# Hybrid FoX and NSA layer on 8 cores: five of eight k-chunks of the adaLN product on VectorE, h on ScalarE, and other orders

## Chip, cores and metric

One Trainium2 chip, 8 cores, each with its own copy of the program and its own 64 of the 512 tokens. There is no exchange between cores. The metric is device time in microseconds of the slowest core; the lower the better.

## What is computed

All in float32, for d_model 1024 and 512 tokens (shortened):

```
shift, scale, gate = split(silu(c) @ w_ada + b_ada, 3)
h = rms_norm(x, g_pre) * (1 + scale) + shift
fq, fk, fv, ff, fz, nq, kc, vc, ks, vs, kw, vw, ng, nz = split(h @ w_in)
o_fox = attention with a forget gate, 8 heads, keys fk, values fv
o_nsa = sigmoid(ng) weighted sum of compressed (kc, vc), selected (ks, vs)
        and window (kw, vw) attention, 8 heads, queries rope(nq)
y = concat(o_fox * silu(fz), o_nsa * silu(nz)) @ w_out
out = x + gate * rms_norm(y, g_post)
```

## The kernel before

**Layout.** d_model stands on the partitions in 8 chunks of 128 (KD = 8). Each core computes h for all 512 tokens, since keys and values of all tokens are needed, and queries and outputs for its own 64. To keep float32 precision at the fast matmul rate, a product of h and a weight is three fp32r products (mm3, lines 894 to 896): hi x hi, hi x lo, lo x hi. ScalarE writes w_hi (high, line 396), GpSimd the rest w_lo (low, line 351); h is cut into h_hi (ScalarE, line 409) and h_lo (VectorE, line 617), the latter from a 32-bit h in h32 (VectorE, line 614).

**Weights** stream through a ring of 11 slots of 512 KB (raw). UNITS gives the order: for each chunk c two tiles of w_ada and one of w_in's first six column tiles (w6), then wq, w2nd, w1k, w1v, fv, gate, wz, wo. SP issues unit n when the unit 11 places earlier is released; smaller inputs (x_own, rope tables, masks and so on) are issued between units.

**Opening.** Squares of x are summed over partitions by TensorE, VectorE writes the variance per token (line 592), GpSimd the roots (line 344), TensorE spreads them over partitions (spread_roots, line 909). keep_awake are products nobody reads.

**The w6 stage.** For each chunk c, TensorE multiplies silu(c) by the two w_ada tiles (ada(c), line 918): eight k-chunks of 128x256 in four column groups of 32, accumulated in ADA_BANK. VectorE copies the result (ada_copy, line 587), TensorE transposes it to columns (columns(c), line 939), VectorE sums the four groups and forms shift and amul (modulation(c), lines 604 to 608). VectorE's pass c is modulation(c), cut_h(c), normalise(c+1), ada_copy(c+1). TensorE's chunk c is 18 products with ada(c+2) after the third group of three and columns(c+2) after the sixth; own_sums and own_spread (chunks 3 and 4) give the own tokens' variance and its root. All of it is written out by hand in each engine's queue, and an engine runs its queue in order.

**After it.** TensorE computes the NSA gate columns (line 1036), then q of own tokens from wq (own_tokens, line 1043), then w2nd (values, two fox key tiles) with q transposes and the compression's hidden layer between its k-chunks. VectorE converts the masks, then rotates keys and writes the compression's input B (line 283). ScalarE's queue is: copies for rotations, gates (it waits for ng_ready), high(8) to high(11), scaled q.

**Attention.** 12 instances, s = 0 to 11, the first 8 of NSA. At each s TensorE runs scores, transposes(s-1), for s < 8 fox_values(s) (12 fv products) and values(s-1), the product of probabilities and values (line 1240). pT, which values reads, has two buffers.

The lines on which the order hangs:

```
for c in range(KD):                      # VectorE
    modulation(c)
    cut_h(c)
    if c + 1 < KD:
        normalise(c + 1)
        ada_copy(c + 1)
```

Of the kernel before, what the change touches and what calls it, by code (L numbers as in the profile page):

```python
# [17 lines left out]
F32 = mybir.dt.float32  # L18
# [6 lines left out]
P = 128  # L25
# [51 lines left out]
NRAW = 11  # L77

# [21 lines left out]
def core_program(nc, d):  # L100

    with ExitStack() as ctx:
# [66 lines left out]
        with ExitStack() as early:  # L169
            xT = sb("xT", [P, KD, SEQ], F32, early)  # L170
            rstd = sb("rstd", [P, SEQ], F32, early)
            rstd_own = sb("rstd_own", [P, OWN], F32, early)
# [28 lines left out]
        with ExitStack() as ffs:  # L201
# [15 lines left out]
        ada_ready, ada_copied, col_ready, mod_done, xn_done, xo_done = (sem(n) for n in (  # L217
            "ada_ready", "ada_copied", "col_ready", "mod_done", "xn_done", "xo_done"))
# [28 lines left out]
        dve_own, pool_own = sem("dve_own"), sem("pool_own")  # L247
# [43 lines left out]
        def _(sp):  # L291
            for i, (k0, k1) in enumerate(XPARTS):
                sp.dma_start(xT[:, k0:k1, :], d["xT"][:, k0:k1, 0:SEQ]).then_inc(x_in[i], 16)
            for n, u in enumerate(UNITS):
# [5 lines left out]
                if u == ("w6", 2):  # L300

                    sp.wait_ge(var_done, NT)
                    sp.dma_start(x_own[:, :, :], d["xT"][:, :, SEQ:XW]).then_inc(xo_in, 16)
                if u == ("w6", 5):
# [3 lines left out]
                if u == ("w6", 6):  # L308
# [5 lines left out]
                if u == ("wq", 4):  # L314
# [11 lines left out]
        def _(pool):  # L326
            def link(ins):

                link.n += 1
                ins.then_inc(pool_own, 1)  # L330
                pool.wait_ge(pool_own, link.n)
            link.n = 0

# [6 lines left out]

            pool.wait_ge(fills_done, 2)
            link(pool.tensor_tensor(rstd_col[:, 0:NT], ones[:, 0:NT], mhalf[:, 0:NT], ALU.pow))
            pool.wait_ge(var_done, NT)
            pool.tensor_tensor(rstd_col[:, 0:NT], var[:, 0:NT], mhalf[:, 0:NT], ALU.pow).then_inc(root_done, 1)
# [14 lines left out]
            for n in range(5):  # L359
                low(n)  # L360
# [3 lines left out]
            for n in range(5, KD):  # L364
                low(n)
# [14 lines left out]
        def _(act):  # L380
# [17 lines left out]
            def own_high(c):  # L398
                act.wait_ge(xo_done, 1)
                act.activation(h_own[:, c, :], x_own[:, c, :], ACT.Identity, bias=shift[:, c:c + 1], scale=amul[:, c:c + 1])\  # L400
                   .then_inc(own_done, 1)

            act.wait_ge(xn_done, 1)
            act.activation(rstd[:, :], RSTD_BANK[:, :], ACT.Copy).then_inc(rstd_done, 1)
            for c in range(KD):
# [5 lines left out]
                if c == 3:  # L411
# [3 lines left out]
                elif c == 5:  # L415
                    act.wait_ge(rstd_ready, 2)
                    act.activation(rstd_own[:, :], OWN_RSTD, ACT.Copy).then_inc(rstd_done, 1)
                elif c >= 6:
                    for k in range(4 * (c - 6), 4 * (c - 5)):
# [1065 lines left out]
```

## Time and profile before

| what | value |
|---|---|
| time, median of 3 runs | 174.69 us (173.46 to 175.31) |
| profiled execution | 174.12 us |
| its span on the slowest core | 172.3 us (cores 170.5 to 172.3) |
| granted TensorE clock, cores | 0.982 to 1.000 |
| TensorE matmul busy | 161.8 us, 94% |
| VectorE, ScalarE, GpSimd busy | 87.4, 68.3, 49.0 us |
| HBM traffic | 39.8 MB, 230 GB/s over the span |

The span runs from the first to the last instruction of the slowest core; 1.8 us of the execution's time lie around it. Busy times of different engines overlap. A busy TensorE says that matmuls were in flight. The end of the w6 stage is at 65.1 us, the start of w2nd at 73.0, the instances run from about 104 to 158, and the output projection closes the kernel.

### The profile page before, as it was taken

Reading aid. Unit: us, or ns where it says so; the run is one execution under the profiler, and the core shown is the slowest. Engines: PE = TensorE matmul, PEld = TensorE weight load, DVE = VectorE, ACT = ScalarE, POOL = GpSimd, SP = SyncE. Lnnn points to the kernel's source line nnn. Section 1 sums busy time; section 2 is a strip of 40 time slices with the busy share of each in tenths; the row PEclk is TensorE's granted clock in tenths of the full one; section 3 lists DMA queues with packets and bytes.
Section 4 is the critical chain, followed back from the end, with each engine's and each line's share of the span. In section 5 each row is a group of like instructions: output and inputs, shape, how many; then the busy total and the mean of one; then the engine's idle time right before and its main releaser. Section 6 shows DMA issues by size and latency. Waiting matters only on the chain.

```text
span 172.3 us, 3192 instructions; the slowest of 8 cores (170.5 to 172.3 us)
## 1 busy us (share of the span) xinstructions
PE 161.8 (94%) x1239; PEld 117.5 (68%) x1239; DVE 87.4 (51%) x185; ACT 68.3 (40%) x138; POOL 49.0 (28%) x44
## 2 busy tenths in 40 slices
PE   6789899999999999969999999999999999999990
PEld 6665666666766886458899887777777765546650
DVE  0342854755446409999710035995783476015412
ACT  3140531443126458513431253469655332235020
POOL 5002444331524203779933060333232000000001
PEclk9999999999999999999999999999999999999998
DMA  4999999999999998899467295033752999993001
GB/s 70 246 321 318 340 312 349 290 301 309 327 332 335 322 318 270 246 302 283 159 165 251 25 306 169 0 124 126 297 167 92 326 282 286 332 353 127 4 0 61
DMA packets 15135, 39.83 MB, mean 231 GB/s; under 512 B 3088, under 2 KB 3600, under 8 KB 15120
## 3 DMA queue, kind: packets, MB, share of 16 engines
q1 hardware_dynamic: 14832, 39.51, 72.5%
q8 instruction: 10, 0.16, 0.5%
q10 hardware_dynamic: 288, 0.11, 0.4%
q14 instruction: 5, 0.04, 0.1%
HBM read 39.35 MB, written 0.26 MB: 230 GB/s over the span
## 4 chain that ended last, share of the span: by engine, by line
PE 45%; issue 25%; DMA 15%; DVE 6%; SPq 5%; POOL 1%; ACT 1%; POOLq 0%; ACTq 0%
DMA selm_raw<-in_selm 9%; PE bank L894 9%; PE bank L896 8%; PE bank L895 8%; DMA xT<-in_xT 5%; SPq L299 3%; PE bank L918 3%; PE bank L1086 2%; PE bank L1004 2%; PE bank L1000 2%; PE bank L1221 2%; PE bank L1009 2%; PE bank L1195 2%; DVE B L283 2%; PE bank L1240 1%
## 5 line engine op out<-in xcount | busy, mean ns | idle before, releaser
L351 POOL TENSOR_TENSOR w_lo<-raw,w_hi 128x768 fp32r<-128x768 f32 (+2 forms) x24 | 36.1, 1511 | 54.8 <-ACT w_hi L396 54.7
L894 PE MATMUL bank<-w_hi,h_hi 128*128 128x264 f32 (+1 forms) x64 | 23.1, 360 | 1.6 <-DVE B L283 1.6
L894 PE MATMUL bank<-h_hi,w_hi 128*128 128x512 f32 x52 | 21.7, 417 | 0.0
L895 PE MATMUL bank<-w_lo,h_hi 128*128 128x264 f32 (+1 forms) x64 | 21.6, 337 | 0.0
L896 PE MATMUL bank<-w_hi,h_lo 128*128 128x264 f32 (+1 forms) x64 | 21.5, 336 | 0.0
L396 ACT ACTIVATE w_hi<-raw 128x768 fp32r<-128x768 f32 (+2 forms) x24 | 16.8, 699 | 11.0 <-DMA raw<-in_w 5.5
L896 PE MATMUL bank<-h_hi,w_lo 128*128 128x512 f32 x52 | 20.4, 393 | 0.0
L895 PE MATMUL bank<-h_lo,w_hi 128*128 128x512 f32 x52 | 20.4, 392 | 0.0
L1043 PE MATMUL bank<-raw,h_own 128*64 128x512 f32 x64 | 15.3, 600 | 0.0
L894 PEld LDWEIGHTS bank<-w_hi,h_hi 128*128 128x128 f32 x64 | 12.0, 188 | 4.5 <-DVE B L283 1.8
L513 ACT ACTIVATE pT<-bank 128x512 f32<-128x512 f32 x12 | 7.2, 597 | 19.8 <-PE bank L1221 19.8
L409 ACT ACTIVATE h_hi<-xT,shift,amul 128x512 fp32r<-128x512 f32 x8 | 6.5, 817 | 17.1 <-DVE amul L608 17.1
L896 PEld LDWEIGHTS bank<-w_hi,h_lo 128*128 128x128 f32 x64 | 12.0, 188 | 1.3
L895 PEld LDWEIGHTS bank<-w_lo,h_hi 128*128 128x128 f32 x64 | 12.1, 189 | 1.0
L894 PEld LDWEIGHTS bank<-h_hi,w_hi 128*128 128x128 f32 x52 | 9.8, 188 | 3.5 <-issue 2.1
L946 PE MATMUL bank<-q_bd 128*128 128x128 f32 x56 | 10.5, 349 | 1.6 <-POOL q_bd L336 1.6
L896 PEld LDWEIGHTS bank<-h_hi,w_lo 128*128 128x128 f32 x52 | 9.8, 188 | 2.3
L376 POOL TENSOR_TENSOR rstd_o<-ssq,mhalf 128x1 f32<-128x1 f32 x1 | 0.6, 552 | 37.4 <-DVE ssq L882 37.4
L946 PEld LDWEIGHTS bank<-q_bd 128*128 128x128 f32 x56 | 9.2, 251 | 2.8 <-POOL q_bd L336 1.6
L895 PEld LDWEIGHTS bank<-h_lo,w_hi 128*128 128x128 f32 x52 | 9.8, 188 | 1.3
L783 DVE SCALAR_TENSOR_TENSOR gacc<-raw,silc,gacc 128x1024 f32<-128x1024 f32 x7 | 10.1, 1441 | 0.1
L918 PE MATMUL bank<-raw,silc 128*32 128x256 f32 x128 | 8.8, 386 | 0.0
(204 smaller groups left out, 260.4 us busy)
## 6 DMA issues: line engine op xcount, KB each, us to landing
raw<-in_ada SPq DMA_DIRECT2D x16, 512.0 KB, 13.2
raw<-in_wq SPq DMA_DIRECT2D x8, 512.0 KB, 15.6
raw<-in_gate SPq DMA_DIRECT2D x8, 512.0 KB, 3.9
raw<-in_wz SPq DMA_DIRECT2D x8, 512.0 KB, 7.2
raw<-in_wo SPq DMA_DIRECT2D x8, 512.0 KB, 8.8
raw<-in_w SPq DMA_DIRECT2D x8, 384.0 KB, 13.3
raw<-in_w2nd SPq DMA_DIRECT2D x8, 260.0 KB, 6.9
raw<-in_fv SPq DMA_DIRECT2D x8, 256.0 KB, 4.8
```

The lines of the kernel that those rows point to most:

```text
L299: sp.dma_start(raw[:, n % NRAW, 0:w], d[kind][i]).then_inc(raw_landed[n % NRAW], 16)
L351: pool.tensor_tensor(w_lo[:, s, 0:w], raw[:, UNIT[u] % NRAW, 0:w], w_hi[:, s, 0:w].bitcast(F32), ALU.subtract).then_inc(split_done, 1)
L396: act.activation(w_hi[:, n % NSPLIT, 0:w], raw[:, UNIT[u] % NRAW, 0:w], ACT.Copy).then_inc(hi_done, 1)
L409: act.activation(h_hi[:, c, :], xT[:, c, :], ACT.Identity, bias=shift[:, c:c + 1], scale=amul[:, c:c + 1])\
L513: act.activation(pT[:, s % 2, :], PT_BANK[:, :], ACT.Copy).then_inc(pt_copied, 1)
L783: dve.scalar_tensor_tensor(gacc[:, :], src, silc[:, 0, k:k + 1], gacc[:, :], ALU.mult, ALU.add)\
L894: pe.matmul(dst, l_hi, r_hi, start=start, stop=False)
L895: pe.matmul(dst, l_hi, r_lo, start=False, stop=False)
L896: return pe.matmul(dst, l_lo, r_hi, start=False, stop=stop)
L918: last = pe.matmul(ADA_BANK[32 * j:32 * j + 32, 0:2 * P], silc[:, 0, k:k + 1].to_broadcast([P, 32]), w[:, 256 * j:256 * j + 256], start=(h ...
L946: pe.matmul(AWAKE_BANK[:, 0:P], q_bd[:, 0, :], q_bd[:, 0, :], start=True, stop=True)
L1043: last = pe.matmul(dst[HD * h:HD * h + HD, :], h_own[:, k, :], w[:, 512 * h:512 * h + 512], start=(k == 0), stop=(k == KD - 1))
```

## The change

- **adaLN product.** For chunks 3 to 7 (C_ACC = 3) TensorE multiplies only k-chunks 0 to 2 (K_ACC = 3), each in a column group of its own; VectorE forms the silu(c)-weighted sum of k-chunks 3 to 7 elementwise in ada_acc (ada_sums: one tensor_scalar, four scalar_tensor_tensor, each 128x256), and a product with ones sums it over partitions in the fourth group. ScalarE copies ADA_BANK for these chunks.
- **h.** From chunk 2 on the 32-bit h is written by ScalarE instead of VectorE.
- **Own tokens.** VectorE sums the squares over the chunks first, so TensorE needs one product; own_sums and own_spread move to chunks 5 and 6; h_own is formed by three VectorE operations over all chunks after the last pass instead of eight ScalarE ones.
- **Gate columns** are taken inside the wq loop, one k-chunk at a time.
- **PV pairs.** At even s up to 8, values(s-2) and values(s-1) run together; at odd s none. The compressed product moves ahead of z_part(0).
- **Opening.** Roots and their spreads in two halves, the second half of product 0 between them; fewer keep_awake ahead of it.
- **Transfers and masks.** x_own, tables and small inputs, and the masks are issued later; the masks' conversion moves behind nk_low on VectorE.

The diff, cut to its core:

```diff
+C_ACC, K_ACC = 3, 3
...
-                if u == ("w6", 2):
+                if u == ("w6", 5):
...
-                if u == ("w6", 5):
+                if u == ("w6", 7):
...
-                if u == ("w6", 6):
+                if u == ("wq", 0):
...
-                if u == ("wq", 4):
+                if u == ("w2nd", 3):
                     sp.dma_start(mask_raw[:, :], d["mask"]).then_inc(mask_in, 16)
                     sp.dma_start(selm_raw[:, :, :], d["selm"]).then_inc(mask_in, 16)
...
             pool.wait_ge(fills_done, 2)
-            link(pool.tensor_tensor(rstd_col[:, 0:NT], ones[:, 0:NT], mhalf[:, 0:NT], ALU.pow))
-            pool.wait_ge(var_done, NT)
-            pool.tensor_tensor(rstd_col[:, 0:NT], var[:, 0:NT], mhalf[:, 0:NT], ALU.pow).then_inc(root_done, 1)
+            for m in (0, 2):
+                pool.wait_ge(var_done, m + 2)
+                pool.tensor_tensor(rstd_col[:, m:m + 2], var[:, m:m + 2], mhalf[:, m:m + 2], ALU.pow).then_inc(root_done, 1)
...
-            for n in range(5):
+            for n in range(7):
...
                 .then_inc(root_done, 1)
-            for n in range(5, KD):
-                low(n)
+            low(7)
...
-            act.wait_ge(xn_done, 1)
-            act.activation(rstd[:, :], RSTD_BANK[:, :], ACT.Copy).then_inc(rstd_done, 1)
...
-                if c == 3:
+                if c == 0:
+                    act.activation(rstd[:, :], RSTD_BANK[:, :], ACT.Copy).then_inc(rstd_done, 1)
+                if c >= 2:
+                    act.wait_ge(h_cut, c)
+                    act.activation(h32[:, :], xT[:, c, :], ACT.Identity, bias=shift[:, c:c + 1], scale=amul[:, c:c + 1])\
+                       .then_inc(h32_done, 1)
+                if c == 5:
...
-                elif c == 5:
-                    act.wait_ge(rstd_ready, 2)
-                    act.activation(rstd_own[:, :], OWN_RSTD, ACT.Copy).then_inc(rstd_done, 1)
-                elif c >= 6:
-                    for k in range(4 * (c - 6), 4 * (c - 5)):
-                        own_high(k)
+                if C_ACC <= c + 1 < KD:
+                    act.wait_ge(ada_ready, c + 2)
+                    act.activation(ada_sb[:, :], ADA_BANK[:, 0:2 * P], ACT.Copy).then_inc(ada_copied, 1)
...
+            act.wait_ge(own_done, 1)
...
+            def ada_sums(c):
+                if c >= C_ACC + 2:
+                    dve.wait_ge(ada_ready, c - 1)
+                acc = ada_acc[:, c % 2, :]
+                for k in range(K_ACC, KD):
+                    u = ("ada", 2 * c + k // 4)
+                    if k in (K_ACC, 4):
+                        dve.wait_ge(raw_landed[UNIT[u] % NRAW], landed(u))
+                    src = raw[:, UNIT[u] % NRAW, 256 * (k % 4):256 * (k % 4) + 256]
+                    if k == K_ACC:
+                        dve.tensor_scalar(acc, src, silc[:, 0, k:k + 1], None, ALU.mult).then_inc(ada_summed, 1)
+                        continue
+                    dve.wait_ge(ada_summed, (KD - K_ACC) * (c - C_ACC) + k - K_ACC)
+                    dve.scalar_tensor_tensor(acc, src, silc[:, 0, k:k + 1], acc, ALU.mult, ALU.add).then_inc(ada_summed, 1)
...
-                dve.tensor_scalar(h32[:, :], xT[:, c, :], amul[:, c:c + 1], shift[:, c:c + 1], ALU.mult, ALU.add).then_inc(h32_done, 1)
+                if c < 2:
+                    dve.tensor_scalar(h32[:, :], xT[:, c, :], amul[:, c:c + 1], shift[:, c:c + 1], ALU.mult, ALU.add)\
+                       .then_inc(h32_done, 1)
...
+            ada_copy(0)
             dve.wait_ge(rstd_ready, 1)
             dve.tensor_tensor(xT[:, 0, :], xT[:, 0, :], RSTD_BANK[:, :], ALU.mult).then_inc(xn_done, 1)
-            ada_copy(0)
...
                     normalise(c + 1)
-                    ada_copy(c + 1)
-                if c == 4:
+                    if c + 1 < C_ACC:
+                        ada_copy(c + 1)
+                if C_ACC <= c + 2 < KD:
+                    ada_sums(c + 2)
+                if c == 5:
+                    dve.wait_ge(osq_own, 1)
+                    dve.tensor_reduce(own_sq[:, :], sq_odd[:, 0, :].rearrange("p (k t) -> p t k", k=KD), AX_X, ALU.add)\
+                       .then_inc(osq_own, 1)
+                elif c == 6:
                     dve.wait_ge(var_ready, 2)
                     dve.tensor_scalar(var[0:OWN, NT:NT + 1], OWN_SUM, 1.0 / DM, EPS, ALU.mult, ALU.add).then_inc(var_done, 1)
-                elif c == 5:
-                    dve.wait_ge(xo_in, 16)
-                    dve.wait_ge(osq_own, 1)
-                    dve.wait_ge(rstd_done, 2)
-                    dve.tensor_tensor(x_own[:, :, :], x_own[:, :, :], rstd_own[:, :].unsqueeze(1).to_broadcast([P, KD, OWN]),
-                                      ALU.mult).then_inc(xo_done, 1)
+            dve.wait_ge(xo_in, 16)
+            dve.wait_ge(rstd_ready, 2)
+            link(dve.tensor_tensor(x_own[:, :, :], x_own[:, :, :], OWN_RSTD.unsqueeze(1).to_broadcast([P, KD, OWN]), ALU.mult))
+            link(dve.tensor_tensor(x_own[:, :, :], x_own[:, :, :], amul[:, :].unsqueeze(2).to_broadcast([P, KD, OWN]), ALU.mult))
+            dve.tensor_tensor(h_own[:, :, :], x_own[:, :, :], shift[:, :].unsqueeze(2).to_broadcast([P, KD, OWN]), ALU.add)\
+               .then_inc(own_done, 1)
...
-            dve.wait_ge(mask_in, 32)
-            for h in range(2):
-                dve.tensor_scalar(mask_n[HD * h:HD * h + HD, :], mask_raw[0:HD, :], -1.0, None, ALU.mult).then_inc(consts_done, 1)
-            dve.tensor_copy(mask_f[:, :], mask_raw[:, :]).then_inc(consts_done, 1)
-            dve.tensor_copy(selm_r[:, :, :], selm_raw[:, :, :]).then_inc(consts_done, 1)
-            dve.wait_ge(own_done, KD)
+            dve.wait_ge(own_done, 1)
...
+            dve.wait_ge(mask_in, 32)
+            for h in range(2):
+                dve.tensor_scalar(mask_n[HD * h:HD * h + HD, :], mask_raw[0:HD, :], -1.0, None, ALU.mult).then_inc(consts_done, 1)
...
-                ada_half(c, 0)
-                ada_half(c, 1).then_inc(ada_ready, 1)
+                if c < C_ACC:
+                    ada_half(c, 0)
+                    ada_half(c, 1).then_inc(ada_ready, 1)
+                    return
+                pe.wait_ge(ada_summed, (KD - K_ACC) * (c - C_ACC + 1))
+                w = wait_raw(("ada", 2 * c))
+                for k in range(K_ACC):
+                    pe.matmul(ADA_BANK[32 * k:32 * k + 32, 0:2 * P], silc[:, 0, k:k + 1].to_broadcast([P, 32]),
+                              w[:, 256 * k:256 * k + 256], start=True, stop=True)
+                pe.matmul(ADA_BANK[32 * K_ACC:32 * K_ACC + 32, 0:2 * P], ones[:, 0:32], ada_acc[:, c % 2, :],
+                          start=True, stop=True).then_inc(ada_ready, 1)
...
-                if c == 5:
+                if c == 7:
                     pe.wait_ge(var_done, NT + 1)
-                if c == 6:
-                    pe.wait_ge(rstd_done, 2)
...
-                pe.wait_ge(osq_own, 1)
-                pe.wait_ge(mod_done, 10)
-                for k in range(KD):
-                    last = pe.matmul(OWN_SUM, sq_odd[:, 0, k * OWN:k * OWN + OWN], ones[:, 0:1], start=(k == 0), stop=(k == KD - 1))
-                last.then_inc(var_ready, 1)
+                pe.wait_ge(osq_own, 2)
+                pe.wait_ge(mod_done, 14)
+                pe.matmul(OWN_SUM, own_sq[:, :], ones[:, 0:1], start=True, stop=True).then_inc(var_ready, 1)
...
-                pe.wait_ge(root_done, 2)
-                pe.wait_ge(mod_done, 12)
+                pe.wait_ge(root_done, 3)
+                pe.wait_ge(mod_done, 16)
...
-            keep_awake(4)
             pe.wait_ge(ident_in, 16)
             pe.wait_ge(silc_done, 1)
             ada_half(0, 0)
+            keep_awake(2)
             pe.wait_ge(root_done, 1)
-            spread_roots(range(NT)).then_inc(rstd_ready, 1)
+            spread_roots(range(2))
             ada_half(0, 1).then_inc(ada_ready, 1)
-            keep_awake(2)
+            pe.wait_ge(root_done, 2)
+            spread_roots(range(2, NT)).then_inc(rstd_ready, 1)
             columns(0)
             keep_awake(4)
...
-                    if c == 3 and i == 3:
+                    if c == 5 and i == 3:
                         own_sums()
-                    if c == 4 and i == 3:
+                    if c == 6 and i == 3:
                         own_spread()
                     if c + 2 < KD and i == 5:
                         columns(c + 2)
...
-            pe.wait_ge(own_done, KD)
-            pe.wait_ge(mod_done, 2 * KD)
-            pe.wait_ge(ng_in, 16)
-            for k in range(KD):
-                last = pe.matmul(NG_BANK[0:OWN, 0:3 * NSA_H], h_own[:, k, :], wng[:, k, :], start=(k == 0), stop=(k == KD - 1))
-            last.then_inc(ng_ready, 1)
+            def gate_columns(k):
+                return pe.matmul(NG_BANK[0:OWN, 0:3 * NSA_H], h_own[:, k, :], wng[:, k, :], start=(k == 0), stop=(k == KD - 1))
...
+            pe.wait_ge(own_done, 1)
+            pe.wait_ge(mod_done, 2 * KD)
+            pe.wait_ge(ng_in, 16)
             pe.wait_ge(ada_copied, KD)
             for k in range(KD):
+                last = gate_columns(k)
+                if k == KD - 1:
+                    last.then_inc(ng_ready, 1)
                 own_tokens("wq", k, Q_BANK, q_used)
...
                 if s == N_NSA:
+                    compressed_products()
                     z_part(0)
...
-                if s >= 1:
+                if s > N_NSA:
+                    values(s - 1)
+                elif s and s % 2 == 0:
+                    values(s - 2)
                     values(s - 1)
                 if s == N_NSA:
-                    compressed_products()
                     z_part(1)
```

## Rows read from the trace of the kernel before

**Rows 1.** The page: its first line, and busy time by engine.

```profile
span 172.3 us, 3192 instructions; the slowest of 8 cores (170.5 to 172.3 us)
PE 161.8 (94%) x1239; PEld 117.5 (68%) x1239; DVE 87.4 (51%) x185; ACT 68.3 (40%) x138; POOL 49.0 (28%) x44
```

**Rows 2.** Windows: stretch, its length, busy us (instructions) by engine, clock, DMA share, GB/s.

```profile
32.30:56.70 24.40, 24.40 (x169) 16.93 (x165) 13.11 (x32) 9.04 (x15) 9.51 (x6) 1.00 0.99 320
56.70:65.10 8.40, 8.40 (x40) 6.67 (x37) 2.30 (x6) 5.10 (x10) 0.92 (x2) 1.00 0.99 319
65.10:73.00 7.90, 7.90 (x49) 4.29 (x48) 7.68 (x13) 5.83 (x12) 4.24 (x4) 1.00 0.85 255
```

**Rows 3.** Chain that ended last: start, us, engine and line; half and whole adaLN product.

```profile
16.61 0.57 PE bank L918 x8
34.88 1.00 PE bank L918 x16
```

**Rows 4.** Timeline, VectorE, chunk 2: start, us, engine line, operation, names, idle before.

```profile
28.27 0.42 DVE L587 COPY ada_sb<-bank 128x256 f32<-128x256 f32 x1 [1.44 <-PE bank L918]
29.59 0.17 DVE L604 TENSOR_REDUCE ada_col<-bank 128x2 f32<-128x8 f32 x1 [0.89 <-PE bank L939]
29.92 0.27 DVE L608 TENSOR_SCALAR amul<-ada_col,bscale,vecT 128x1 f32<-128x1 f32 x1
30.22 0.55 DVE L614 TENSOR_SCALAR h<-xT,amul,shift 128x512 f32<-128x512 f32 x1
31.20 0.69 DVE L617 TENSOR_TENSOR h_lo<-h,h_hi 128x512 fp32r<-128x512 f32 x1 [0.43 <-ACT h_hi L409]
31.81 0.68 DVE L599 TENSOR_TENSOR xT<-xT,rstd 128x512 f32<-128x512 f32 x1
```

**Rows 5.** Timeline, ScalarE, chunks 2 and 3.

```profile
30.28 0.81 ACT L409 ACTIVATE h_hi<-xT,shift,amul 128x512 fp32r<-128x512 f32 x1 [3.40 <-DVE amul L608]
31.98 0.85 ACT L396 ACTIVATE w_hi<-raw 128x768 fp32r<-128x768 f32 x1 [0.89 <-DMA raw<-in_w]
```

**Rows 6.** Groups by line, VectorE: shapes, count, busy us, mean ns; a 256-wide operation.

```profile
L690 DVE SCALAR_TENSOR_TENSOR q_lo<-bank,q_hi 128x256 fp32r<-128x256 f32 x1 | 0.4, 414 | 0.0
```

**Rows 7.** Timeline, VectorE beside GpSimd, at two places.

```profile
18.84 1.82 POOL L351 TENSOR_TENSOR w_lo<-raw,w_hi 128x768 fp32r<-128x768 f32 x1 [3.45 <-ACT w_hi L396]
18.90 2.05 DVE L614 TENSOR_SCALAR h<-xT,amul,shift 128x512 f32<-128x512 f32 x1
...
114.88 1.30 POOL L351 TENSOR_TENSOR w_lo<-raw,w_hi 128x512 fp32r<-128x512 f32 x1 [3.49 <-ACT w_hi L396]
115.23 2.03 DVE L783 SCALAR_TENSOR_TENSOR gacc<-raw,silc,gacc 128x1024 f32<-128x1024 f32 x1
```

**Rows 8.** One tile, gacc: count, durations ns (min/median/max), first and last start, form.

```profile
L783 DVE SCALAR_TENSOR_TENSOR gacc<-raw,silc,gacc x7: 1248/1285/2027, 113.3 to 140.1; 128x1024 f32<-128x1024 f32 x7
```

**Rows 9.** Timeline of all engines between the w6 stage and w2nd.

```profile
64.60 1.79 DVE L652 TENSOR_SCALAR mask_n<-mask_raw 64x512 f32<-64x512 f32 x2 [5.32 <-DMA selm_raw<-in_selm]
68.27 0.38 ACT L438 ACTIVATE gates<-bank 64x12 f32<-64x12 f32 x2
69.88 2.61 ACT L396 ACTIVATE w_hi<-raw 128x520 fp32r<-128x520 f32 x4 [1.24 <-DMA raw<-in_w2nd]
70.59 5.06 POOL L351 TENSOR_TENSOR w_lo<-raw,w_hi 128x520 fp32r<-128x520 f32 x4 [0.93 <-ACT w_hi L396]
73.03 0.39 PE L894 MATMUL bank<-w_hi,h_hi 128*128 128x264 f32 x1
75.98 0.39 PE L894 MATMUL bank<-w_hi,h_hi 128*128 128x264 f32 x1 [1.59 <-DVE B L283]
```

**Rows 10.** Timeline, TensorE, values and the scores behind it, in one instance.

```profile
121.80 0.69 PE L1240 MATMUL bank<-vnf,pT 128*64 128x64 f32 x16
122.41 0.50 PE L1195 MATMUL bank<-nk_hi,q_hi 64*128 64x512 f32 x2
122.75 0.40 PE L1195 MATMUL bank<-nk_hi,q_lo 64*128 64x512 f32 x2
```

More of the change, by code:

```diff
@@ L171, in core_program @@
             rstd = sb("rstd", [P, SEQ], F32, early)
-            rstd_own = sb("rstd_own", [P, OWN], F32, early)
+            own_sq = sb("own_sq", [P, OWN], F32, early)
+            ada_acc = sb("ada_acc", [P, 2, 2 * P], F32, early)
             ada_sb = sb("ada_sb", [P, 2 * P], F32, early)
@@ L216, in core_program @@
         tanhc_done, silc_done = sem("tanhc_done"), sem("silc_done")
-        ada_ready, ada_copied, col_ready, mod_done, xn_done, xo_done = (sem(n) for n in (
-            "ada_ready", "ada_copied", "col_ready", "mod_done", "xn_done", "xo_done"))
+        ada_ready, ada_copied, col_ready, mod_done, xn_done, ada_summed = (sem(n) for n in (
+            "ada_ready", "ada_copied", "col_ready", "mod_done", "xn_done", "ada_summed"))
         h_hi_done, own_done, h32_done, h_cut = (sem(n) for n in ("h_hi_done", "own_done", "h32_done", "h_cut"))
@@ L246, in core_program @@
             "osq_done", "osum_ready", "ovar_done", "orstd_done", "omul_done", "o_done", "stored"))
-        dve_own, pool_own = sem("dve_own"), sem("pool_own")
+        dve_own = sem("dve_own")
         ident = kon[:, K_ID:K_ID + P]
@@ L326, in _ @@
         def _(pool):
[L327 to L332, printed above, removed]
             pool.memset(ones[:, :], 1.0).then_inc(fills_done, 1)
@@ L396, in high @@
                 act.activation(w_hi[:, n % NSPLIT, 0:w], raw[:, UNIT[u] % NRAW, 0:w], ACT.Copy).then_inc(hi_done, 1)
[L398 to L401, printed above, removed]
-            act.wait_ge(xn_done, 1)
-            act.activation(rstd[:, :], RSTD_BANK[:, :], ACT.Copy).then_inc(rstd_done, 1)
             for c in range(KD):
@@ L712, in _ @@
             nk_low(1)
+            dve.wait_ge(mask_in, 32)
+            for h in range(2):
+                dve.tensor_scalar(mask_n[HD * h:HD * h + HD, :], mask_raw[0:HD, :], -1.0, None, ALU.mult).then_inc(consts_done, 1)
+            dve.tensor_copy(mask_f[:, :], mask_raw[:, :]).then_inc(consts_done, 1)
+            dve.tensor_copy(selm_r[:, :, :], selm_raw[:, :, :]).then_inc(consts_done, 1)
             hid_dve(0)
```

## The prediction, made before the changed kernel was run

> **What bounds the kernel now.** I read the page first. TensorE is busy for 161.8 of 172.3 us [rows 1]; a change must take work from it or give it a wait. The windows come next: in the 24.4 us of chunks 2 to 5 and the 8.4 us of chunks 6 and 7 TensorE is busy all the time at the full clock, while VectorE has 13.11 and ScalarE 9.04 us of work in the first of them [rows 2]. That looks like room, but GpSimd has 9.51 us too, and what counts is VectorE's turn in order: what each pass waits for, and what it is late for. The timeline of VectorE, ScalarE and GpSimd has the lengths of one pass [rows 4, 5]. DMA is at 0.99 in both windows, so a faster TensorE could soon wait for weights; a slower one would not. The timeline after 65.1 us shows the only mid-kernel stall of TensorE: 1.59 us on VectorE's B, because VectorE sat until 64.60 waiting for the masks [rows 9].
>
> **TensorE's savings.** A whole adaLN product takes 1.00 us of its chain, half a one 0.57 [rows 3]. Products 3 to 7 become three products and one of the sum, in four column groups like a half: 5 x 0.43 = 2.15 us less. The own sums shrink from eight products to one, an estimate of 0.6 us. Chunks 6 and 7 hold nothing but their 36 products, 8.4 / 36 = 0.233 us each [rows 2], so 4.2 a chunk; with 0.6 for the short adaLN product and an estimated 0.3 for the columns and the change of kind a chunk asks 5.1 us of TensorE, against 24.4 / 4 = 6.1 us before with the own sums in it.
>
> **VectorE's pass, which the savings hang on.** The new pass is modulation(c), cut_h(c), normalise(c+1), ada_sums(c+2), in this order. Count from the end of amul(c), called a(c). Before, for chunk 2, amul ends at 29.92 + 0.27 = 30.19, h_hi starts 0.09 later and takes 0.81, h_lo starts at 31.20 and the normalise 0.61 later [rows 4, 5]. Now the 32-bit h is a second pass on ScalarE behind h_hi, since DVE's own version goes: 0.09 + 2 x 0.81 + 0.1 = 1.8 until cut_h starts, where it was 1.0. Then 0.61 + 0.61, so the sums start at a + 3.0. The five sums are 128x256; a scalar_tensor_tensor of that size took 0.414 [rows 6] (that one reads PSUM; the bounds are 0.35, a quarter of the 1024-wide minimum of 1.248 [rows 8] with a little for the start, and 0.45), and each waits for the one ahead (0.03): 5 x 0.44 = 2.2, to a + 5.2. The next reduce to amul is 0.60 (29.59 to 30.19 [rows 4]). A pass is 5.8 us if nothing else interferes, more than TensorE's 5.1. So from chunk 3 on VectorE sets the pace. Moved off VectorE are a copy of 0.42 and the h of 0.55 [rows 4], which were mostly in waits; added are 2.2 us in a line.
>
> **What meets the sums.** ScalarE's order is high(c), h_hi(c), h32(c), the copy of ada_sb (0.4), then high(c+1) of 0.85 [rows 5]. So GpSimd gets low(c+1) at about a + 1.7 + 0.4 + 0.85 = a + 2.95, just as VectorE turns from the normalise to the sums at a + 3.0. The trace has this meeting: a tensor_scalar that started 0.06 behind GpSimd's w_lo took 2.05 us instead of 0.55 and ended 0.3 after it; a scalar_tensor_tensor on gacc that ran beside one took 2.03 and ended 1.08 after GpSimd [rows 7], where the median is 1.285 [rows 8]. Both forms are what ada_sums consists of (SBUF in, SBUF out). w_lo of 768 columns is 1.82 us. I take 1.6 us lost per pass (the first 0.15 of an instruction overlaps): pass = 7.4 us. Bounds: 0 if VectorE always gets in first, 1.8.
>
> The Trainium skill ("SBUF — State Buffer", section "Who interferes with whom") says that a VectorE instruction with two SBUF inputs, or in a 2-port mode, and a GpSimd instruction that reads SBUF exclude each other for the whole instruction, and that the one that starts first wins. By the rows alone one could also read the 2.03 as a rate of about a fifth while both run, which would cost 1.5 a pass; by the rule it is the whole remainder, 1.8. The end differs by about 1 us over four passes.
>
> **The sum for the w6 stage.** Before TensorE starts chunk 2 at 32.3. Now ada_sums(3) starts at 28.69, when the copy of chunk 2 is done. Its second tile is the transfer before w6's third unit, whose landing ended ScalarE's wait at 31.98 [rows 5]; 384 KB at 320 GB/s [rows 2] put it at 30.7, and x_own, 256 KB, no longer ahead of it, makes 29.9. Four sums more: 31.7, so a(2) = 32.3 instead of 30.19, cut_h(2) ends at 34.8 and TensorE, ready at 31.9, waits 2.9 us. Then a(5) = 32.3 + 3 x 7.4 = 54.5; ada_sums(7) ends 5.2 + 1.6 later, 61.3; the own reduction (0.6) and modulation(6) (0.6): a(6) = 62.5. TensorE's columns(7) now wait for the own variance, which VectorE writes after cut_h(6) and the normalise, 3.15 us later: chunk 6 starts at 65.9. Its 4.2, own_spread's 0.4 and chunk 7's 4.2 bring the end to 74.7, where it was 65.1: **+9.6 us**. The unblocked pass of 5.8 gives a(5) = 49.7, sums to 54.9, chunk 6 at 59.5, end 68.3: +3.2. The three passes over own tokens after cut_h(7) (3 x 0.7, behind own_spread, so done near 71.4) lie beside chunk 7; ScalarE, which now waits for them ahead of the rotations, gets its first bank at about the same time.
>
> **After the stage.** Call its end T. The masks' conversion leaves the head of the queue, so VectorE starts the rotations when the banks are ready and B is done about 4 us earlier relative to T: the stall of 1.59 goes. In its place: ng_ready is now signalled by the last gate column, inside the wq loop at about T + 7 x 1.0, not at T + 0.9. ScalarE stands at this wait ahead of high(8). Then 0.38 for the gates, 0.65 for high(8), 5.06 / 4 = 1.3 for low(8) [rows 9]: TensorE can start w2nd at T + 9.7, where it started at 73.03 = T + 7.9. Queued behind the wait are high(9) to high(11) and the scaled q; they were early enough. Net +1.8 - 1.6 = **+0.2** (bounds -2.0, if the wait is hidden, and +1). Interleaving the gate columns saves at most the 0.9 us they took and is inside this figure. The mask conversions move to the place ahead of hid_dve(0), where VectorE waits for two other engines anyway: 0; uncovered they are the 1.79 of [rows 9] and two casts, about 2.7 us of VectorE.
>
> **PV pairs.** At odd s the 16 products of values (0.61, 121.80 to 122.41) go and with them two changes between kinds of product (0.11 behind: the scores' first step is 0.34 against 0.23 [rows 10]; I take about as much ahead); at even s they come back as 0.61. That is 4 x 0.2 = **-0.8** (0 to -1.2). Nobody waits for them: pT has two buffers and pv_done is asked for two instances later.
>
> **Opening and transfers.** The second half of product 0 runs before the last two root spreads, so at most 0.57 us leaves the start [rows 3]. It is swallowed at ada_sums(3), which waits for its transfer: 0 (-0.5 at best). Moving x_own, the tables and the masks back by one to three places brings weights 0.8 to 1.8 us sooner; on a slower TensorE that buys nothing.
>
> **Sum.** +9.6 + 0.2 - 0.8 = +9.0 on the profiled execution's 174.1 us (span 172.3 and 1.8 around it): 183.1. The median of the three runs is 174.7, 0.6 higher; I stay with 183.
>
> **Rivals.**
> 1. VectorE is slower than TensorE but never blocked (GpSimd's subtraction falls into its 1.8 us wait for h32): 174.1 + 3.2 + 0.2 - 0.8 = 176.7. For it: the meeting is decided by 0.05 us of estimates. Against: ScalarE's order ties low(c+1) to h32(c), and whichever instruction yields, 1.8 us of GpSimd must fit in a line of VectorE work without gaps.
> 2. The other side: VectorE keeps pace and TensorE's savings arrive. This holds if a pass takes under 5.1 us, which needs a sum of 0.30 us or less instead of 0.44 and no blocking. Then -2.15 - 0.6 - 0.8 - 0.3 (opening) + 0.2 = -3.65: 170.5. For it: VectorE is 51% busy overall and 13.11 of 24.4 here. Against: the 256-wide row is 0.414, and two effects would have to be absent at once where the pass is made of them.
> 3. TensorE, now waiting over 2 us of every 7.4, is granted a lower clock. Before, the clock stayed 1.00 through [rows 2]. At 1.2 in place of 2.4 GHz a pass would ask 10.2 us of TensorE, 2.8 more than VectorE's; two such passes and a slow start of what follows give 183 + 6 = 189. Against: gaps of 1 to 1.6 us (75.98 for one [rows 9]) left the clock untouched.
>
> **Chances.** Forecast 0.66, rival 1 0.16, rival 2 0.12, rival 3 0.06. The forecast's own range is 180 to 185.5. The range for 8 in 10 reaches down to take in rival 1 and up for a block of 1.8 and part of rival 3: 175.3 to 187. A difference of about 1% is what a measurement of this kernel can tell from none. Faster by over 1%: rival 2 and a little, 0.13. Within 1%: the low part of rival 1, 0.07. Slower: 0.80.
>
> **What would show it.** Right: VectorE without gaps from the normalise to the end of the sums; the first or second sum of each chunk 1.5 us too long with w_lo beside it; adaLN matmuls of TensorE released by VectorE's sum in chunks 2 to 5, some 2 us each; 7.4 us between the amuls; a wait for cut_h at chunk 2 and for the own variance before chunk 6; a w2nd start released by GpSimd about 9.7 us after the stage. Wrong: TensorE's adaLN matmuls without a wait, amuls 5.1 us apart (rival 2) or 5.8 (rival 1), a clock under 1 (rival 3).

## The result, and the profile after

The changed kernel takes 186.16 us (median of 4 runs, 185.72 to 186.37); the kernel before, run beside it, 174.5 (173.46 to 175.31). The ratio is 1.0648, with a 95% interval of 1.0603 to 1.0693: slower, by 11.3 us at those medians. The profiled execution took 186.37 us. In some executions the cores of one die are granted a lower clock and the time is longer (182.64 us once in e2 and 200.7 once in e4 below, where the others of e4 took 183.81 to 185.15); ratios leave them out.

The page of the changed kernel, to be read against [rows 1]:

```profile
span 184.6 us, 3096 instructions; the slowest of 8 cores (182.2 to 184.6 us)
PE 161.6 (88%) x1177; PEld 115.8 (63%) x1177; DVE 101.8 (55%) x202; ACT 70.4 (38%) x140; POOL 50.4 (27%) x44
L603 DVE SCALAR_TENSOR_TENSOR ada_acc<-raw,silc,ada_acc 128x256 f32<-128x256 f32 x20 | 11.1, 554 | 1.1
```

TensorE runs 62 matmuls fewer and is busy for 0.2 us less, in a span 12.3 us longer: the rest is waits. VectorE has 14.4 us more to do. The windows show where. The first three are one pass each in the place of chunks 2 to 5 of [rows 2], the last goes from the end of the stage to w2nd (slowest core, core 1; columns as in [rows 2]):

```profile
33.80:41.40 7.60, 4.89 (x27) 3.07 (x19) 5.54 (x11) 2.52 (x4) 2.09 (x1) 0.78 1.01 319
41.40:49.10 7.70, 5.43 (x36) 3.70 (x28) 5.59 (x11) 2.53 (x4) 2.12 (x1) 1.00 0.99 300
49.10:56.70 7.60, 5.36 (x32) 3.69 (x28) 5.56 (x10) 2.53 (x4) 2.12 (x1) 1.00 1.00 331
77.52:87.12 9.60, 8.01 (x49) 3.03 (x48) 7.52 (x13) 5.37 (x12) 3.24 (x4) 1.00 0.62 176
```

TensorE, busy all the time in [rows 2], now works 4.9 us in the first of these passes and 5.4 in the next two, of 7.6 each. VectorE's 5.6 and the 1.82 it waits for ScalarE's h make 7.4: hardly a gap is left in its turn. The timeline of the same core, three engines together, answers to [rows 4, 5, 7]:

```profile
41.17 0.27 DVE L616 TENSOR_SCALAR amul<-ada_col,bscale,vecT 128x1 f32<-128x1 f32 x1
42.26 0.80 ACT L403 ACTIVATE h<-xT,shift,amul 128x512 f32<-128x512 f32 x1
43.26 0.69 DVE L627 TENSOR_TENSOR h_lo<-h,h_hi 128x512 fp32r<-128x512 f32 x1 [1.82 <-ACT h L403]
43.87 0.68 DVE L607 TENSOR_TENSOR xT<-xT,rstd 128x512 f32<-128x512 f32 x1
44.13 2.12 POOL L346 TENSOR_TENSOR w_lo<-raw,w_hi 128x768 fp32r<-128x768 f32 x1 [5.51 <-ACT w_hi L390]
44.47 1.93 DVE L600 TENSOR_SCALAR ada_acc<-raw,silc 128x256 f32<-128x256 f32 x1
46.50 2.05 DVE L603 SCALAR_TENSOR_TENSOR ada_acc<-raw,silc,ada_acc 128x256 f32<-128x256 f32 x4
48.79 0.27 DVE L616 TENSOR_SCALAR amul<-ada_col,bscale,vecT 128x1 f32<-128x1 f32 x1
...
60.17 3.43 DVE L603 SCALAR_TENSOR_TENSOR ada_acc<-raw,silc,ada_acc 128x256 f32<-128x256 f32 x4
63.52 1.06 DVE L644 TENSOR_REDUCE own_sq<-sq_odd 128x64 f32<-128x512 f32 x1
64.82 0.27 DVE L616 TENSOR_SCALAR amul<-ada_col,bscale,vecT 128x1 f32<-128x1 f32 x1
68.12 0.14 DVE L648 TENSOR_SCALAR var<-bank 64x1 f32<-64x1 f32 x1
...
84.67 0.38 ACT L431 ACTIVATE gates<-bank 64x12 f32<-64x12 f32 x2 [4.00 <-PE bank L1058]
85.79 5.28 POOL L346 TENSOR_TENSOR w_lo<-raw,w_hi 128x520 fp32r<-128x520 f32 x4 [3.69 <-ACT w_hi L390]
87.12 0.39 PE L912 MATMUL bank<-w_hi,h_hi 128*128 128x264 f32 x1 [1.59 <-POOL w_lo L346]
```

From amul to amul it is 7.62 us; in the kernel before, where TensorE set the pace [rows 2], it was 5.3 (table below). The first sum of a pass takes 1.93 us and ends 0.15 behind GpSimd's w_lo (44.13 + 2.12 = 46.25, 44.47 + 1.93 = 46.40). Two passes later, where the first sum got through, the four behind it took 3.43 instead of 2.05: w_lo met one of those. Core 7 shows the same meeting in an earlier pass, with less of w_lo left:

```profile
26.93 1.84 POOL L346 TENSOR_TENSOR w_lo<-raw,w_hi 128x768 fp32r<-128x768 f32 x1 [2.97 <-ACT w_hi L390]
27.45 1.47 DVE L600 TENSOR_SCALAR ada_acc<-raw,silc 128x256 f32<-128x256 f32 x1
```

Here 1.32 us of w_lo were left when the sum started, above 1.78, and again the sum ended 0.15 behind it. So the sum, which alone takes 0.35, stands still while w_lo runs: had it crept on at a fifth of its rate, it would have been done within the 1.78 us, and not 0.15 later.

Of the waits of TensorE on core 1 these are new (those of the opening, 1.6 us for q_bd there among them, the kernel before has as well):

```profile
PE bank L950 <- issue: 5.6, 4, 2.3
PE bank L912 <- DVE h_lo L627: 2.3, 1, 2.3
PE bank L912 <- POOL w_lo L346: 1.6, 1, 1.6
PE bank L964 <- DVE var L648: 1.3, 1, 1.3
PE bank L1222 <- DVE negm L859: 0.5, 1, 0.5
PE bank L1113 <- POOL B L286: 0.4, 1, 0.4
```

L950 is the short adaLN product. Its wait stands as "issue", with no releaser named: it starts at 48.65, and the four sums end at 46.50 + 2.05 = 48.55.

One core is not enough for what follows, so here are means over all eight cores of a profiled execution, read from the timelines of each: the start of amul(2), amul(2) to amul(5) (three passes), amul(5) to amul(6), amul(6) to T (the first matmul behind the w6 stage), T to the first of w2nd, from there to the end, the span, and the slowest core's span.

```
kernel            a(2)   2-5    5-6   6-T    T      T-w2nd w2nd-end span   slowest
before            29.74  15.85  6.16  13.35  65.10  7.94   98.43    171.47 172.3
after             31.88  22.84  8.39  12.95  76.06  9.61   97.44    183.11 184.6
e1 no sums        30.57  15.05  5.58  14.31  65.52  9.61   97.42    172.55 173.9
e2 sums only      32.52  19.54  7.84  11.39  71.30  7.94   97.39    176.62 177.2
e3 low held       32.14  18.10  7.02  12.72  69.98  9.61   97.43    177.03 178.6
e4 gate loop      31.97  22.84  8.39  12.89  76.09  7.94   96.94    180.97 182.6
e5 h by VectorE   31.78  17.25  6.99  11.89  67.92  9.61   97.41    174.94 176.6
e6 best           29.63  14.51  5.59  14.30  64.03  7.94   96.89    168.86 169.4
e7 masks, pairs   30.44  16.06  6.16  13.34  66.00  7.95   96.94    170.89 172.3
e8 pairs          30.10  15.73  6.15  13.34  65.33  7.94   97.13    170.40 172.0
```

Ratios below are to the kernel before, run beside the experiment on the same chip. Beside e1 to e4 its median was 175.21 us, beside e5 to e8 174.19; differences under a microsecond are read from the ratios and from the table, not across the two groups.

### The profile page after: what moved, and what is told of

It is laid out like the page before. It is cut to its first block, busy times and chain, and to the rows that moved or that the text cites. A ratio compares the mean times of both kernels' runs of the same rounds, so it can differ in the third digit from the quotient of the medians.

```text
span 184.6 us, 3096 instructions; the slowest of 8 cores (182.2 to 184.6 us)
## 1 busy us (share of the span) xinstructions
PE 161.6 (88%) x1177; PEld 115.8 (63%) x1177; DVE 101.8 (55%) x202; ACT 70.4 (38%) x140; POOL 50.4 (27%) x44
## 4 chain that ended last, share of the span: by engine, by line
PE 36%; issue 25%; DVE 17%; POOL 6%; DMA 6%; ACT 5%; SPq 2%; POOLq 0%; DVEq 0%; ACTq 0%
PE bank L912 6%; DVE ada_acc L603 6%; DMA raw<-in_ada 6%; PE bank L914 6%; PE bank L913 6%; PE bank L1064 4%; POOL B L286 3%; DVE ada_acc L600 3%; POOL w_lo L346 3%; ACT h L403 2%; PE bank L1113 2%; PE bank L936 2%; DVE xT L607 2%; PE bank L1024 2%; SPq L296 2%
## 5 line engine op out<-in xcount | busy, mean ns | idle before, releaser
L346 POOL TENSOR_TENSOR w_lo<-raw,w_hi 128x768 fp32r<-128x768 f32 (+2 forms) x24 | 37.8, 1582 | 64.3 <-ACT w_hi L390 64.2
L912 PE MATMUL bank<-h_hi,w_hi 128*128 128x512 f32 x52 | 22.6, 434 | 2.3 <-DVE h_lo L627 2.3
L914 PE MATMUL bank<-h_hi,w_lo 128*128 128x512 f32 x52 | 21.6, 416 | 0.0
L913 PE MATMUL bank<-h_lo,w_hi 128*128 128x512 f32 x52 | 21.6, 416 | 0.0
L1064 PE MATMUL bank<-raw,h_own 128*64 128x512 f32 x64 | 16.0, 607 | 0.0
L627 DVE TENSOR_TENSOR h_lo<-h,h_hi 128x512 fp32r<-128x512 f32 x8 | 5.5, 693 | 11.8 <-ACT h L403 10.9
L914 PEld LDWEIGHTS bank<-h_hi,w_lo 128*128 128x128 f32 x52 | 10.4, 201 | 2.4
L603 DVE SCALAR_TENSOR_TENSOR ada_acc<-raw,silc,ada_acc 128x256 f32<-128x256 f32 x20 | 11.1, 554 | 1.1
L913 PEld LDWEIGHTS bank<-h_lo,w_hi 128*128 128x128 f32 x52 | 10.4, 199 | 1.5
L971 PE MATMUL bank<-q_bd 128*128 128x128 f32 x48 | 9.1, 353 | 1.6 <-POOL q_bd L332 1.6
## 6 DMA issues: line engine op xcount, KB each, us to landing
raw<-in_w SPq DMA_DIRECT2D x8, 384.0 KB, 11.3
```

The lines of the kernel that those rows point to most:

```text
L346: pool.tensor_tensor(w_lo[:, s, 0:w], raw[:, UNIT[u] % NRAW, 0:w], w_hi[:, s, 0:w].bitcast(F32), ALU.subtract).then_inc(split_done, 1)
L603: dve.scalar_tensor_tensor(acc, src, silc[:, 0, k:k + 1], acc, ALU.mult, ALU.add).then_inc(ada_summed, 1)
L912: pe.matmul(dst, l_hi, r_hi, start=start, stop=False)
L913: pe.matmul(dst, l_hi, r_lo, start=False, stop=False)
L914: return pe.matmul(dst, l_lo, r_hi, start=False, stop=stop)
L971: pe.matmul(AWAKE_BANK[:, 0:P], q_bd[:, 0, :], q_bd[:, 0, :], start=True, stop=True)
```

## The experiments

**e1: the changed kernel without its sums.** VectorE forms no partial sums and TensorE does all eight k-chunks of every product.

```diff
-C_ACC, K_ACC = 3, 3
+C_ACC, K_ACC = 8, 3
```

> The changed kernel with C_ACC = 8: all eight k-chunks of every adaLN product stay on TensorE and VectorE forms no sums; h by ScalarE, own tokens, gate columns, PV pairs, opening and transfers stay as changed. Theory 1 (VectorE's sums and their meeting with GpSimd set the pace of the w6 stage): the amuls of chunks 2 to 5 stand 5.5 to 6 us apart instead of 7.62, TensorE has no gaps ahead of the adaLN products, and the time is 172 to 175 us. Theory 2 (the other edits, above all h by ScalarE, carry most of the cost): the time stays above 180 us.

174.96 us, ratio 0.998 (0.9946 to 1.0014). All of the loss goes with the sums, and the rest of the change costs nothing on balance. The amuls stand 5.0 us apart, less than the 5.5 to 6 expected. Among TensorE's waits on the slowest core are these; the first lies in the opening, at 15 us, and on no other core is it over 1.4:

```profile
PE bank L936 <- DMA raw<-in_ada: 2.9, 1, 2.9
PE bank L912 <- POOL w_lo L346: 1.6, 1, 1.6
PE bank L1222 <- DVE negm L859: 0.5, 1, 0.5
PE bank L1113 <- POOL B L286: 0.5, 1, 0.5
```

The wait ahead of w2nd is therefore not a result of the sums.

**e2: the sums alone, in the kernel before.** ada_sums, the short product and ScalarE's copy of ada_sb are put in; 32-bit h stays on VectorE, and own sums, masks, pairs and opening stay as they were.

```diff
+                if C_ACC <= c + 2 < KD:
+                    ada_sums(c + 2)
...
-                    ada_copy(c + 1)
+                    if c + 1 < C_ACC:
+                        ada_copy(c + 1)
```

> The kernel before with the sums alone: five k-chunks of products 3 to 7 by VectorE, ScalarE copying ADA_BANK for them; h by VectorE and everything else as before. Theory 1: a pass of VectorE is shorter than in the changed kernel by what ScalarE's second pass over h costs in waiting (0.8 us), so about 6.9 us, still blocked by GpSimd; the stage ends near 72 us and the stall at B goes, since the masks are long there: 178 to 181 us. Theory 2 (ScalarE's h is the main cost): 172 to 175 us.

180.23 us, ratio 1.0265 (1.023 to 1.03). The sums alone make the kernel slower. The first two passes, whose sums met w_lo, are 6.8 and 6.7 us on average, where 6.9 was expected: 0.8 to 0.9 less than 7.6, since VectorE does not wait for ScalarE's h. In the third w_lo came later and met the next h instead, and the pass is 6.0. That makes the mean of 6.5.

**e3: GpSimd held until the sums are done.** In the changed kernel GpSimd's subtraction for chunk n (3 to 6) waits for the sums of product n + 1. Nothing is taken out, a wait is added.

```diff
+                if C_ACC <= n < KD - 1:
+                    pool.wait_ge(ada_summed, (KD - K_ACC) * (n + 2 - C_ACC))
```

> The changed kernel with one wait more: GpSimd starts the subtraction for chunk n (n = 3 to 6) only when VectorE has finished the sums for chunk n+1. Theory 1 (the two exclude each other): the first or second sum falls from 1.9 to 0.35 us, GpSimd's subtraction lies beside the modulation and VectorE's wait for h, the amuls stand 6.0 to 6.1 us apart instead of 7.62, and four times 1.55 us go: 179 to 181 us. Rival (VectorE's instruction is slow for another reason, for instance its operands in the ring): the 1.9 us stays and the time is 186 us or more, since w_lo comes later.

179.93 us, ratio 1.0258 (1.0229 to 1.0288): an added wait saves 6.1 us on the mean of the cores. The timeline has the sums and w_lo apart, both at their short lengths:

```profile
39.63 1.84 POOL L348 TENSOR_TENSOR w_lo<-raw,w_hi 128x768 fp32r<-128x768 f32 x1 [8.77 <-DVE ada_acc L605]
...
43.02 0.35 DVE L602 TENSOR_SCALAR ada_acc<-raw,silc 128x256 f32<-128x256 f32 x1
43.47 2.05 DVE L605 SCALAR_TENSOR_TENSOR ada_acc<-raw,silc,ada_acc 128x256 f32<-128x256 f32 x4
```

A pass is 6.03 us, 1.58 less, which is 1.93 - 0.35 of the blocked sum. The subtraction now lies in VectorE's wait for ScalarE's h.

**e4: the gate columns in their own loop ahead of wq, as before.**

```diff
             for k in range(KD):
                 last = gate_columns(k)
-                if k == KD - 1:
-                    last.then_inc(ng_ready, 1)
+            last.then_inc(ng_ready, 1)
+            for k in range(KD):
                 own_tokens("wq", k, Q_BANK, q_used)
```

> The changed kernel with the gate columns in a loop of their own ahead of wq, as in the kernel before. Theory 1 (the interleaved columns hold ScalarE's gates and so w2nd's first w_hi and w_lo back): the 1.59 us of waiting for GpSimd ahead of w2nd go, w2nd starts about 8.0 us after the w6 stage instead of 9.6, and the time is 184.2 to 185.2 us. Rival (the delay is hidden by the later wait for B): 186 us.

184.79 us, ratio 1.052 (1.0474 to 1.0565). In the table T to w2nd falls from 9.61 to 7.94, the value before, and the last part from 97.44 to 96.94: the 0.4 us wait for B goes too. Both belonged to the gate signal.

**e5: e3, and 32-bit h given back to VectorE.**

```diff
-                if c < 2:
+                if True:
                     dve.tensor_scalar(h32[:, :], xT[:, c, :], amul[:, c:c + 1], shift[:, c:c + 1], ALU.mult, ALU.add)\
...
-                if c >= 2:
+                if False:
```

> The kernel with GpSimd's subtraction held until the sums are done, and in it the 32-bit h given back to VectorE in all chunks (a tensor_scalar of 0.55 us in place of ScalarE's second pass of 0.81). A pass there was 6.03 us, with VectorE idle for 1.82 us of it, waiting for ScalarE's h, while GpSimd's subtraction started 0.1 us ahead of a(c+1) and ran 1.84. Theory 1 (VectorE's tensor_scalar and GpSimd exclude each other on SBUF): h starts 0.3 us behind the subtraction, takes about 1.7 us instead of 0.55, h_lo starts at a + 1.8 as before, a pass stays 5.9 to 6.1 us and the time 179.4 to 180.6. Theory 2 (only the sums suffer beside GpSimd; the second pass on ScalarE is a cost of its own): h takes 0.55, h_lo starts at a + 1.0, a pass is 5.2 us, close to the 5.1 that TensorE asks, five passes save 0.8 each, and the time is 175.5 to 176.8.

178.08 us, ratio 1.0208 (1.0169 to 1.0246), between the two ranges. The timeline says why:

```profile
32.16 0.26 DVE L618 TENSOR_SCALAR amul<-ada_col,bscale,vecT 128x1 f32<-128x1 f32 x1
32.46 0.55 DVE L625 TENSOR_SCALAR h<-xT,amul,shift 128x512 f32<-128x512 f32 x1
...
37.29 1.84 POOL L348 TENSOR_TENSOR w_lo<-raw,w_hi 128x768 fp32r<-128x768 f32 x1 [8.05 <-DVE ada_acc L605]
37.39 0.27 DVE L618 TENSOR_SCALAR amul<-ada_col,bscale,vecT 128x1 f32<-128x1 f32 x1
37.69 1.72 DVE L625 TENSOR_SCALAR h<-xT,amul,shift 128x512 f32<-128x512 f32 x1
43.40 0.27 DVE L618 TENSOR_SCALAR amul<-ada_col,bscale,vecT 128x1 f32<-128x1 f32 x1
```

The pass from amul(2) to amul(3), whose h met nothing, took 5.23 us; the next, whose h started behind w_lo, 6.01. So theory 1's mechanism holds, h of 1.72 us included, but I had priced every pass as blocked, and the first pass and the stretch behind amul(6) (11.89 against e3's 12.72) are not, or less. VectorE has about 4.8 us of work in such a pass (6.01 less the 1.17 that h lost) and GpSimd 1.84 that can't lie beside most of it; moving h from one engine to the other does not get round that.

**e6: all that is good of the change.** The changed kernel without the sums, with e4's gate loop and h on VectorE (the edits of e1, e4 and e5 together).

> The changed kernel without its sums (all eight k-chunks on TensorE in every chunk), with the gate columns in a loop of their own ahead of wq and h by VectorE: what is left is the own sums, the queue places, the masks, the PV pairs and the opening. Without the sums alone it was 174.96, and 1.60 us of that was TensorE's wait for w_lo at the start of w2nd. Theory 1 (that wait is the gate signal's, the B stall is gone with the masks, PV pairs give 0.5): 173.0 to 173.9, 1 us or more under the kernel before. Rival (the gain is swallowed elsewhere, by the transfers or by B): 174.5 to 175.3.

172.4 us (171.22 to 173.73), ratio 0.9895 (0.9845 to 0.9945). That is below the 173.0 to 173.9 expected, 1% under the kernel before with the interval clear of 1, and better than both kernels. Its page (core 5, one of two with the longest span):

```profile
span 169.4 us, 3143 instructions; the slowest of 8 cores (168.2 to 169.4 us)
PE 158.2 (93%) x1217; PEld 115.0 (68%) x1217; DVE 89.8 (53%) x188; ACT 65.2 (39%) x129; POOL 50.5 (30%) x44
```

TensorE has 3.6 us less work than in [rows 1] (2.9 on the mean of all cores), and the span is 2.9 us shorter: this time waits have not eaten it. By the table, amul(2) to T takes 34.40 us against 35.36 before: some 1.0 us, most of it in the stretch where the eight products of the own sums were (2 to 6: 20.10 against 22.01, of which the move of the own sums behind amul(6) gives 0.95 back). The last part takes 96.89 against 98.43.

**e7 and e8: masks and PV pairs, in the kernel before.** e8 has the pairs alone, e7 the masks' conversion behind nk_low(1) as well.

```diff
-                if s >= 1:
+                if s > N_NSA:
+                    values(s - 1)
+                elif s and s % 2 == 0:
+                    values(s - 2)
                     values(s - 1)
```

> The kernel before with two parts of the change alone: the mask conversions behind nk_low(1), and the PV pairs. Theory 1: the stall of 1.59 us on B goes, the pairs give 0.5 net, nothing comes in their place: 2.1 us under the kernel before, ratio 0.988 (0.985 to 0.992). Rival: the B stall comes back as a wait somewhere up to hidden(0), since VectorE's masks (1.79 us and two casts) now stand ahead of it: ratio 0.995 to 1.000.

> The kernel before with the PV pairs alone (and compressed_products moved with them). The prediction had -0.8 us; the changed kernel's trace suggests -0.5, with a new wait of 0.5 us for negm at s = 2. Theory 1: ratio 0.995 to 0.9985, and the trace has the negm wait. Rival (no kind-change cost is saved): ratio 0.9995 to 1.003.

e7: 173.82 us, ratio 0.9952 (0.9923 to 0.9982); e8: 174.09, ratio 0.9982 (0.9946 to 1.0018). e8 can't be told from no change by its time; e7's gain is 0.8 us where I had expected 2.1. That time is in the rival's range, but not for its reason: no wait for B, or in its place, is left on any core of e7 (T to w2nd 7.95, the rest 96.94). The waits of two other cores of the kernel before show the step that was wrong. Cores 2 and 6:

```profile
core 2 of [0, 1, 2, 3, 4, 5, 6, 7], span 171.8 us
PE bank L894 <- DVE B L283: 0.7, 1, 0.7
...
core 6 of [0, 1, 2, 3, 4, 5, 6, 7], span 171.4 us
PE bank L894 <- DVE B L283: 1.6, 1, 1.6
```

The stall on B was 1.6 us on core 0, which is the one in [rows 9], and on core 6; it was 0.9, 0.7, 0.9 and 0.6 on four more and nothing on cores 3 and 5. The mean is 0.8. The end of the kernel is set by the slowest core: core 3, without a stall, ended at 171.6, so taking the stall from the others could bring the end from 172.3 to 171.6 at most. Nor is the stall the same in every execution. e8 keeps the masks where they were, and in its profiled execution only cores 1 and 5 stalled, for 0.7 and 0.9, a mean of 0.2. In both executions the cores stalled on which VectorE had the masks 1.6 us or less before the end of the stage, and none did with 2.05 or more: it hangs on when the transfer lands. e7's profile has two waits that core 0 of the kernel before does not:

```profile
PE bank L915 <- DMA raw<-in_ada: 0.7, 1, 0.7
PE bank L1192 <- DVE negm L838: 0.5, 1, 0.5
```

The first, at 36 us, is none of e7's making: its edit moves no transfer, and core 5 of the kernel before waits 1.0 us there. The pairs are better read from the table. Before, w2nd to the end is 98.43, less the mean stall of 0.8 is 97.6; e7 has 96.94 without a stall, and e8 97.13 less its 0.2, the same. So they are worth 0.7 us, and that is net of the 0.5 for negm, at s = 2, where the scores now come before VectorE is ready for them. It is on all eight cores of e7 and e8.

## Why the prediction was right, and where its terms were off

The forecast was 183.0 us with a range of 175.3 to 187.0. The median of 186.16 lies in that range, but above the forecast's own 180 to 185.5. The mechanism was right and is shown: it goes when the sums go (e1), comes with them alone (e2), and a fifth of each pass goes when GpSimd is kept off them (e3). The Trainium skill's rule cited in the prediction ("SBUF — State Buffer", "Who interferes with whom") is borne out: a sum ends 0.15 us behind w_lo with 1.32 us of it left as with 1.78, so the loss is the remainder of w_lo less some 0.2, and not a rate. The meeting was forecast from a lead of w_lo of 0.05 us; it was 0.34, and in the last pass, where the sums were 0.19 ahead, the second of them was blocked, as the argument against rival 1 had it. Against the mean of the cores the terms were:

- **Start of the stage.** amul(2) 2.1 us later: forecast 2.1, measured 31.88 - 29.74 = 2.14, with TensorE's wait for h_lo 2.3 to 2.4 instead of 2.9. That the size fits is in part luck. The forecast had the second sum wait for its transfer until 29.9. On six cores it waited, 0.3 to 0.8 us, on cores 1 and 7 not at all, and on all but core 1 the first sum had met w_lo already (0.40 to 1.47 us instead of 0.35), which the forecast left out; the second sum started at 29.6 on average, and four sums took 2.05 instead of 1.8.
- **The pass.** Forecast 7.4, measured 7.61. A sum in the row of four is 0.52 us start to start, not 0.44: I had priced it from a 256-wide operation that reads PSUM and writes another type [rows 6]. The block is 1.58, as taken. Three passes make 0.6 us.
- **amul(5) to amul(6).** Forecast 8.0, measured 8.39: the reduction of the own squares is 1.06 us, not 0.6.
- **amul(6) to T.** Forecast 12.2 from the end of amul, measured 12.95 from its start, 12.7 from its end. The wait for the own variance is there, 1.3 us, and chunk 6 starts 3.5 us behind the end of amul(6) on core 1, forecast 3.4. The slower clock (below) adds about 0.2 to the mean: e3, at full clock there, has 12.72 from the start.
- **T to w2nd.** Forecast 9.7, measured 9.61; the releasers are those named, one after the other. The four terms that the prediction gives for it add up to 9.3, though, and not 9.7. e4 gives back all of the increase.
- **The stall on B.** This step failed: -1.6 was the stall of the one core whose trace I read, and -0.8 is the mean in that execution. And 0.4 came in its place at hidden(0) on every core, again through the gate signal, where I had counted nothing.
- **PV pairs.** Forecast -0.8, measured -0.7 with the wait of 0.5 for negm in it, where I had written that nobody waits for them.
- **Opening.** Forecast 0; amul(1) starts at 24.10 on average, 24.09 before.
- **TensorE's own savings.** 2.15 us of products and 0.6 of own sums were hidden behind VectorE's pace, as forecast. Where the sums are gone (e6), the stage is 1.0 us shorter than before, and the products it has fewer there are those of the own sums; no run shows the 2.15 in the time.

On the mean of the cores that makes +10.96 for the stage (forecast 9.6) and +0.68 behind it (forecast -0.6), 11.6 in all instead of 9.0. The rest of the 12.3 us between the two profiled executions is spread: the slowest core lies 1.5 us above the mean, 0.8 before. It is core 1, where VectorE could square its last piece of x only at 13.99, after 2.31 us of waiting for it to land; its amul(0) lies 2.8 us behind core 0's. Before, the masks and some weights were waited for, which may have drawn early and late cores together; that is argued, and no run tried it.

**Rival 1** (unblocked, 176.7) and **rival 2** (VectorE keeps pace, 170.5) are excluded by the 1.9 us sums. e3 removes the block from the sums and still has 179.93, 3 us above rival 1: by the table 1.7 of that are in the stage (a pass is then 6.03 and not 5.8, and the own reduction was mis-sized there as well) and 1.3 behind it (the stall, and the second wait through the gate signal). Rival 2's condition, a pass under 5.1, was not met even in the pass of e5 in which nothing was blocked and VectorE did not wait for a second pass of ScalarE over h (5.23).

**Rival 3** (a lower clock) happened in part and cost little of the difference. The window 33.80 to 41.40 has a granted clock of 0.78. Behind the 2.3 us wait for h_lo the products of chunk 2 came 0.43 us apart, the 1.2 GHz level, instead of 0.23, and the next adaLN product then waited 0.4 instead of 2.3 us: VectorE's pace hid it. The granted clock fell two or three times within the stage on every core (once or twice in e2, once on six cores in e3), and never there in the kernel before, e1, e5 and e6. On core 5 one fall reached into chunk 6, where nothing hides it: amul(6) to amul(7) was 5.48 us there, 4.37 on core 1, and by the end of the stage core 5 had lost 1.5 us on core 1. The gap of 1.6 us left the clock alone before; of those of 2.3 some were followed by a fall and some not (the windows 41.40 to 49.10 and 49.10 to 56.70 are at 1.00).

## What to carry to other kernels

Work moved to an engine with idle time pays only if it fits in that engine's turn: write the turn down in order, with what each step waits for, and add up one pass; 51% busy said nothing, 5.8 us against 5.1 said all. Then ask which other engine's instructions hold its own up, and put them where they don't meet; here one added wait was worth 6 us. And a stall seen on one core is to be read on all of them, and in more than one execution, before its removal is counted.

## What had not been expected of the hardware

- The block works both ways. w_lo, 1.84 us alone, took 2.12 where it started 0.26 us behind the normalise (two SBUF inputs, 0.68 long, so 0.42 of it left); it lost 0.28, and the first sum, 0.34 behind it, lost 1.58 in turn. Small operations were not held up: amul (128x1) took 0.27 us at 37.39 in e5 with w_lo running since 37.29.
- A tensor_reduce over eight strided pieces, 128x64 out of 128x512, took 1.05 to 1.08 us on the cores of e5 while w_lo ran beside most of it, and 1.04 to 1.06 alone: it is slow by itself, and not blocked.
- On the same program and in the same execution, cores differ by up to 3.4 us at amul(0) (17.40 to 20.82; before it was 2.2, 17.27 to 19.48). On the latest it was the landing of x that VectorE waited for.
